# Rotary partners in the second mixing block: a VectorE shuffle in place of a permutation matmul

## The diff under test

VectorE's `stream_shuffle` copies the two tiles with partitions 0 to 7 and 8 to 15 of every 32 exchanged and the others in place, into the buffer that then takes the second product. The sign of the exchanged term, so far in the permutation matrix, goes into the sine table, which is zero on channels without rotation. The three permutation matmuls of each layer go, and so does their wait; `rope` waits for the projection itself, and its second product reads SBUF where it read PSUM.

```diff
-    put("sin2", np.sin(ang))
+    put("sin2", np.where(ch < 8, -1.0, 1.0)[:, None] * np.sin(ang))
...
-    def turn(pe, i):
-        projected(pe, Q_MB + i)
-        if i == 0:
-            norm.wait_rs(pe)
-        TE.matmul(banks[i][:, :], cst("rotb"), PJ[:, S_MBQ + 2 * i:S_MBQ + 2 * i + 2, :],
-                  start=True, stop=True).then_inc(*up("turned"))
+    PARTNER = [8, 9, 10, 11, 12, 13, 14, 15, 0, 1, 2, 3, 4, 5, 6, 7] + list(range(16, 32))
 
     def rope(dve, ch, i):
...
-        dve.wait_ge(*at("turned", i + 1))
+        projected(dve, Q_MB + i)
         src = PJ[:, S_MBQ + 2 * i:S_MBQ + 2 * i + 2, :]
-        ch.post(V.tensor_tensor(R1[:, :, :], src, tab("cos2"), ALU.mult))
-        ch(V.tensor_tensor(R2[:, :, :], two(banks[i][:, :]), tab("sin2"), ALU.mult))
+        ch.post(V.stream_shuffle(R2.rearrange("p j t -> p (j t)"), src.rearrange("p j t -> p (j t)"), PARTNER))
+        ch(V.tensor_tensor(R1[:, :, :], src, tab("cos2"), ALU.mult))
+        ch(V.tensor_tensor(R2[:, :, :], R2[:, :, :], tab("sin2"), ALU.mult))
         ch(V.tensor_tensor(src, R1[:, :, :], R2[:, :, :], ALU.add), "roped")
...
         pe.wait_ge(sem("second_in"), 16)
-        turn(pe, 0)
         stick_scores(pe, 4)
-        turn(pe, 1)
-        turn(pe, 2)
         stick_scores(pe, 5)
         proj(pe, 7)
```

## What the kernel has to compute

```python
def partial_rotary(t, pos):                     # t [B,H,T,64]
    half = ROPE_DIMS // 2                       # 8
    ang = pos[:, None] * inv_freq[None, :]
    cos, sin = jnp.cos(ang), jnp.sin(ang)
    x1, x2, rest = tf[..., :half], tf[..., half:ROPE_DIMS], tf[..., ROPE_DIMS:]
    return jnp.concatenate([x1 * cos - x2 * sin, x2 * cos + x1 * sin, rest], axis=-1)

q_mb = partial_rotary(split_heads(mb_q, MOBA_HEADS), pos)
k_mb = partial_rotary(split_heads(mb_k, MOBA_HEADS), pos)
o_mb = moba_attention(q_mb, k_mb, split_heads(mb_v, MOBA_HEADS))
```

## Baseline

| | |
|---|---|
| time, median of 3 (lowest, highest) | 940.28 us (938.91, 940.81) |
| the profiled execution's span | 938.7 us |
| PE busy, share of the span | 916.4 us, 98% |
| DVE busy | 680.7 us, 73% |
| ACT busy | 555.8 us, 59% |
| chain that ended last, by engine | PE 67%, DVE 20%, ACT 7%, issue 3% |

### One profiled run, no edit

How to read it: one execution, slowest core, us unless ns; L and a number is a source line. 1 busy time by engine, 2 the same in 40 slices (tenths; PEclk the granted TensorE clock), 3 DMA queues, 4 the chain that set the end, 5 groups by cost and what they waited for, 6 DMA issues and landing times.

```text
span 938.7 us, 20423 instructions
## 1 busy us (share of the span) xinstructions
PE 916.4 (98%) x8848; PEld 869.5 (93%) x8848; DVE 680.7 (73%) x972; ACT 555.8 (59%) x851; POOL 7.6 (1%) x12
## 2 busy tenths in 40 slices
PE   8899999999999999999999999999999999999996
PEld 7788799999999999878999999999989899989896
DVE  6899667866664589976777666448799679588675
ACT  6873566654443588355754544338587667585665
POOL 0010000000000001000000000000000000000000
PEclk9999999999999999999999999999999999999998
DMA  8342115665554544211466655554544335444231
GB/s 324 151 174 95 48 56 188 214 261 183 201 201 180 180 163 151 98 64 46 140 251 232 250 192 182 204 197 135 179 136 138 132 135 180 147 168 157 93 135 67
DMA packets 24169, 150.94 MB, mean 161 GB/s; under 512 B 2960, under 2 KB 3472, under 8 KB 7056
## 3 DMA queue, kind: packets, MB, share of 16 engines
q1 hardware_dynamic: 24080, 149.64, 44.7%
HBM read 147.26 MB, written 1.05 MB: 158 GB/s over the span
## 4 chain that ended last, share of the span: by engine, by line
PE 67%; DVE 20%; ACT 7%; issue 3%; SPq 1%; DMA 1%; DVEq 0%; ACTq 0%
PE bank L1914 9%; PE bank L1912 8%; PE bank L1913 8%; DVE w_lo L277 6%; PE bank L2145 4%; PE bank L1936 3%; PE bank L1934 3%; PE bank L1935 3%; PE bank L2146 3%; PE bank L2147 3%; ACT w_hi L271 2%; PE bank L1075 1%; PE bank L2177 1%; PE bank L589 1%; PE bank L1165 1%
## 5 line engine op out<-in xcount | busy, mean ns | idle before, releaser
L277 DVE TENSOR_TENSOR w_lo<-w_raw,w_hi 128x1024 fp32r<-128x1024 f32 x256 | 306.0, 1224 | 106.2 <-ACT w_hi L271 105.5
L271 ACT ACTIVATE w_hi<-w_raw 128x1024 fp32r<-128x1024 f32 x256 | 259.4, 1054 | 206.3 <-PE bank L1914 104.9
L1912 PE MATMUL bank<-act_hi,w_hi 128*128 128x256 f32 x704 | 194.5, 276 | 0.0
L1913 PE MATMUL bank<-act_lo,w_hi 128*128 128x256 f32 x704 | 194.3, 276 | 0.0
L1914 PE MATMUL bank<-act_hi,w_lo 128*128 128x256 f32 x704 | 194.3, 276 | 0.0
L1912 PEld LDWEIGHTS bank<-act_hi,w_hi 128*128 128x128 f32 x704 | 132.2, 188 | 0.1
L1913 PEld LDWEIGHTS bank<-act_lo,w_hi 128*128 128x128 f32 x704 | 132.2, 188 | 0.0
L1914 PEld LDWEIGHTS bank<-act_hi,w_lo 128*128 128x128 f32 x704 | 132.2, 188 | 0.0
L2145 PE MATMUL bank<-act_hi,w_hi 128*128 128x256 f32 x352 | 100.2, 285 | 0.3
L2147 PE MATMUL bank<-act_hi,w_lo 128*128 128x256 f32 x352 | 97.7, 278 | 0.0
L2146 PE MATMUL bank<-act_lo,w_hi 128*128 128x256 f32 x352 | 97.7, 278 | 0.0
(11 more groups left out here) (367 smaller groups left out, 1982.1 us busy)
## 6 DMA issues: line engine op xcount, KB each, us to landing
w_raw<-in_w_ffn SPq DMA_DIRECT2D x66, 1024.0 KB, 4.8
w_raw<-in_w_mix SPq DMA_DIRECT2D x62, 1024.0 KB, 4.9
small_w<-in_small SPq DMA_DIRECT2D x2, 1280.0 KB, 7.6
w_raw<-in_w_mix SPq DMA_DIRECT2D x8, 256.0 KB, 6.3
x_res<-in_x_channels SPq DMA_DIRECT2D x4, 256.0 KB, 6.1
probs<-in_w_mix SPq DMA_DIRECT2D x2, 512.0 KB, 7.5
probsT<-in_w_mix SPq DMA_DIRECT2D x1, 1024.0 KB, 10.1
mem<-in_mem_channels SPq DMA_DIRECT2D x1, 1024.0 KB, 7.2
```

The lines of the kernel that those rows point to most:

```text
L271: self.nc.scalar.activation(hi, self.piece(self.raw_slot(g), p), ACT.Copy).then_inc(self.hi_ready, 1)
L277: self.nc.vector.tensor_tensor(lo, self.piece(self.raw_slot(g), p), hi.bitcast(fp32), ALU.subtract).then_inc(self.lo_ready, 1)
L1912: TE.matmul(o, hi[:, w], HI[:, k, :], start=(k == 0 and x == 0), stop=False)
L1913: TE.matmul(o, hi[:, w], LO[:, k, :], start=False, stop=False)
```

## Timing with the edit

Slower: a run takes 0.52% more time than it did.

The changed kernel took 945.11 us (median of 4, 944.22 to 945.77); beside it the kernel before took 940.17 us. The ratio is 1.0052 with a 95% interval of 1.0039 to 1.0065: about 4.9 us slower, between 3.7 and 6.1.

The account below looks back on a forecast made before the run. VectorE's full string up to chunk 9's low half was taken to bound the second block's layers; three copies add about 1.9 us a layer, 2 x 1.9 = 3.8, 940.3 + 3.8 = 944.1 us, 8 in 10 between 941.3 and 946.5.

Parts of the forecast that it names:

- the freed matmuls would buy nothing: Second block, both layers: six permutation matmuls removed, 3.0 us of TensorE a layer; about 1.3 us kept, the rest idle before chunk 9.
- TensorE would keep about 1.3 us up to chunk 7: Of the 3.0 us a layer freed, TensorE keeps about 1.3 up to chunk 7, then must wait for that chunk's low half.
- the price of a step: Added VectorE copy of 128x512 in each rotary step: 0.60 to 0.75 us, three making about 1.9 us a layer.
- TensorE would not catch up behind the string: After chunk 9's low half, about 1.9 us later a layer, TensorE is nearly without a gap and doesn't catch up.
- VectorE would: Behind the low half of chunk 9, which comes about 1.9 us later, VectorE catches up; no size given for this.

## Looking back

### Why the prediction was right, and what was under-sized

- **The outcome.** Forecast were 944.1 us, between 941.3 and 946.5; measured 945.11.
- **The main cause.** The change puts a VectorE shuffle into each of three rotary steps. They lie in a string in which VectorE goes from step to step almost without a gap (two softplus steps, the low halves of weight chunks 7 to 9, the rotary steps), and the end of the string, the second low half of chunk 9, is what TensorE waits for. The string grew from 19.60 to 21.88 us in each of two layers, 4.55 us together; the kernel became 4.9 us slower (940.17 to 945.11, ratio interval 1.0039 to 1.0065). With the third step moved behind the string, and nothing else changed, the loss fell to 1.5 us.
- **That the freed matmuls would buy nothing was right.** They had held TensorE about 3.0 us a layer. With matmuls and shuffles both in the program it took 944.42 us, which can't be told from the change's 945.11. With neither, it took 940.61 us against 939.95 before, no measurable difference; in its first layer TensorE's time went into waits of 2.40 us before chunk 7 and 0.85 us before the second half of chunk 9.
- **That TensorE would keep about 1.3 us up to chunk 7 held for chunk 7's start, and lasted in one layer only.** It started chunk 7 about 1.1 us sooner in both, counted from the string's start (4.15 us after it where it was 5.29 in the first), and nothing came of it, because chunk 9 waited for VectorE. In the first layer of the profile the granted clock then fell to 0.50 for about 3 us, and chunk 7's end released ScalarE 11.68 us after the string's start, where it had been 11.10: the lead was gone. In the second layer the clock held, and the lead became a wait of 2.35 us before chunk 9. The string was 21.88 us in both, so the fall of the clock cost nothing here.
- **The term that was under-sized is the price of a step.** Predicted: a copy of 0.60 to 0.75 us, 1.9 us a layer. Measured: 2.28 us a layer, 0.76 a step, of which two parts account for 0.73. The shuffle adds 0.62 us from its start to the next. Another 0.11 us comes from the order of waits: before, the first product overlapped with the start of the second (0.60 us between their starts); after, the second waits for both, and the starts lie 0.71 us apart. With a semaphore for the shuffle alone the starts lay 0.60 us apart again and the string was 21.51 us, 1.9 us over that of before. So the price taken for the shuffle, from a product of the same size, was good: twice 1.9 us are the 3.8 us forecast. The term without a place in the sum was the wait, and with it the strings grew by 4.55 us; the kernel without it took 943.56 us.
- **The Trainium skill on the shuffle.** "VectorE: DVE Perf Modes", section "The perf-mode tier table", lists a shuffle of 2048 elements at about 2400 ns for 2-byte numbers, in the same mode (1×) for float32, and a two-input float32 operation at 2293 ns. The trace agrees at 512 elements that the shuffle is a little dearer: 738 ns busy against 682 for the product before the change.
- **The Trainium skill on the waits.** The same page of the Trainium skill, section "The DRAIN you can't avoid", reports for eight copies in a row that a semaphore after each cost nothing extra. Between these two-input products the wait costs 0.11 us, so for them the measurement decides.
- **That TensorE would not catch up behind the string was right; that VectorE would, in part.** From the string's end to the next string's start TensorE's way was 123.18 us before and 122.98 after, and from the second string's end to the program's end 90.82 and 90.85: of twice 2.28 us it made up 0.2. VectorE, in the first layer, began the low half of chunk 10 only 0.45 us after the string's end where it had been 1.86, because waits of 0.96 and 0.27 us for ScalarE fell away; in the second it waits for TensorE behind the string in both kernels (0.83 and 0.82 us).

### What to carry to other kernels

An engine that shows 98% busy can still be the one that waits: read in the stretch itself which release ends last, and charge a swap between two engines only for what it does there. Moving work off TensorE onto VectorE inside a full VectorE string costs the whole of the new operation, and the freed TensorE time turns into waiting. When an operation is put into a chain of short ones, look also at which neighbours overlapped before and now wait, and place work that is needed only later behind the operation that releases the other engine: here, one of the three steps moved so cut the loss from 4.9 to 1.5 us. Not all of it came back, in part because TensorE then waited for steps behind the moved one.

### What the runs showed of the hardware

A TensorE that stood still for 2.40 us was sometimes granted half its clock afterwards, and sometimes not, in the same program. The two rows are the first matmul after the gap in the two layers, from the changed kernel's timeline (idle before in brackets):

```profile
688.96 0.52 PE L2150 MATMUL bank<-w_hi,act_hi 128*128 128x256 f32 x1 [2.40 <-DVE w_lo L277]
...
833.83 0.35 PE L2150 MATMUL bank<-w_hi,act_hi 128*128 128x256 f32 x1 [2.39 <-DVE w_lo L277]
```

The gaps are equal. After the first the granted clock was 0.50 (1.2 GHz) for about 3 us; after the second it stayed at 1.00 (2.4 GHz). Three microseconds behind each gap (stretch, length, then PE, PEld, DVE, ACT, POOL, clock, DMA share, GB/s):

```profile
689.00:692.00 3.00, 3.00 (x14) 3.00 (x15) 2.93 (x6) 2.97 (x4) 0.00 (x0) 0.50 0.36 57
833.86:836.86 3.00, 3.00 (x26) 3.00 (x27) 2.93 (x6) 2.97 (x4) 0.00 (x0) 1.00 0.37 55
```

Over the four profiled programs that have this gap (the change, neither operation, the third step later, the wait for the shuffle alone) the clock fell in four of eight cases, for 3 to 3.5 us each time, with TensorE busy throughout; behind a second gap of 2.35 us, before chunk 9 in the changed kernel's second layer, it did not fall. In all three programs that kept the matmuls there is no gap at this place, and the clock never fell here (six cases). That the matmuls, of no use for the end, keep the clock up fits this, but with one profile of each program it is not shown. In the change the fall cost nothing. With the third step moved, where TensorE no longer waited for VectorE, the way from chunk 7 to the second half of chunk 9 took 15.71 and 15.81 us with the fall, and 14.01 with the matmuls and without it. The Trainium skill, "TensorE: Matmul & The Clock Gate", section "What's actually happening", describes a gate that sets one of two clocks by how busy the engine has been; the trace's two levels agree.
